# Low parts of the attention's weights in two halves, the second half later and with its own wait

**Trace summary.** How to read it: one execution, slowest core, us unless ns; L and a number is a source line. 1 busy time by engine, 2 the same in 40 slices (tenths; PEclk the granted TensorE clock), 3 DMA queues, 4 the chain that set the end, 5 groups by cost and what they waited for, 6 DMA issues and landing times.

```text
span 481.1 us, 9728 instructions
## 1 busy us (share of the span) xinstructions
PE 441.7 (92%) x3800; PEld 409.6 (85%) x3800; DVE 346.3 (72%) x678; ACT 266.4 (55%) x545; POOL 90.0 (19%) x93
## 2 busy tenths in 40 slices
PE   1799999979985999998979999999999999999997
PEld 1688778778864778887979998999999999989996
DVE  3567997998999575446787788888888888844350
ACT  4646656546554757556546556655555566644240
POOL 3370033023000436000282534000000100300000
PEclk9999999989998999999999999999999999999999
DMA  9997759584820689933553666666666654564401
GB/s 257 317 308 223 182 183 340 172 273 139 264 85 4 204 240 274 258 81 95 169 172 97 170 177 167 181 178 174 176 176 178 184 170 152 180 199 138 158 24 45
DMA packets 100498, 86.16 MB, mean 179 GB/s; under 512 B 3998, under 2 KB 93398, under 8 KB 100446
## 3 DMA queue, kind: packets, MB, share of 16 engines
q1 hardware_dynamic: 95010, 66.60, 47.9%
q0 software_dynamic: 5248, 18.88, 12.0%
q10 hardware_dynamic: 196, 0.08, 0.1%
HBM read 81.67 MB, written 2.10 MB: 174 GB/s over the span
## 4 chain that ended last, share of the span: by engine, by line
PE 49%; DVE 23%; ACT 15%; issue 11%; POOL 1%; ACTq 1%; DVEq 0%
PE pw L1064 34%; ACT whi L728 10%; DVE wlo L1527 6%; DVE cv L1955 2%; PE pw L1226 2%; DVE glo L1961 2%; DVE cv L1952 2%; PE pw L1178 2%; PE pw L1197 1%; PE pw L1160 1%; PE pw L1261 1%; DVE flags L1626 1%; PE pw L1277 1%; POOL gates L666 1%; PE pw L1101 1%
## 5 line engine op out<-in xcount | busy, mean ns | idle before, releaser
L1527 DVE TENSOR_TENSOR wlo<-raw,whi 128x2048 fp32r<-128x2048 f32 (+3 forms) x59 | 131.9, 2235 | 50.7 <-ACT whi L728 47.4
L1064 PE MATMUL pw<-xhi,wlo 128*128 128x264 f32 x360 | 112.2, 312 | 7.5 <-issue 2.8
L1064 PE MATMUL pw<-xlo,whi 128*128 128x264 f32 x360 | 103.0, 286 | 0.0
L1064 PE MATMUL pw<-xhi,whi 128*128 128x264 f32 x360 | 102.8, 285 | 0.0
L728 ACT ACTIVATE whi<-raw 128x2048 fp32r<-128x2048 f32 (+2 forms) x41 | 75.7, 1845 | 38.0 <-PE pw L1064 38.0
L1064 PE MATMUL pw<-nhi,wlo 128*128 128x264 f32 x320 | 91.6, 286 | 1.1 <-POOL nlo L707 0.8
L1064 PE MATMUL pw<-nlo,whi 128*128 128x264 f32 x320 | 90.7, 283 | 0.0
L1064 PE MATMUL pw<-nhi,whi 128*128 128x264 f32 x320 | 90.6, 283 | 0.0
L1064 PEld LDWEIGHTS pw<-xhi,wlo 128*128 128x128 f32 x360 | 68.5, 190 | 19.6 <-issue 16.0
L1064 PE MATMUL pw<-ghi,wlo 128*128 128x264 f32 x240 | 69.8, 291 | 4.6 <-issue 2.3
L1064 PEld LDWEIGHTS pw<-xlo,whi 128*128 128x128 f32 x360 | 68.7, 191 | 0.3 <-issue 0.2
(11 more groups left out here) (330 smaller groups left out, 687.8 us busy)
## 6 DMA issues: line engine op xcount, KB each, us to landing
raw<-in_w_up SPq DMA_DIRECT2D x44, 512.0 KB
raw<-in_w_in SPq DMA_DIRECT2D x10, 1024.0 KB
raw<-in_w_down SPq DMA_DIRECT2D x8, 1024.0 KB
raw<-in_w_in SPq DMA_DIRECT2D x13, 512.0 KB
raw<-in_w_out SPq DMA_DIRECT2D x4, 1024.0 KB
raw<-in_w_down SPq DMA_DIRECT2D x4, 768.0 KB
raw<-in_w_proj_a SPq DMA_DIRECT2D x4, 512.0 KB
raw<-in_w_proj_b SPq DMA_DIRECT2D x4, 512.0 KB
```

The costliest lines, as they stand in the source:

```text
L1064: ins = nc.tensor.matmul(bank[:, col:col + T], weight(w, k), x[:, chunk(k), :], start=(first and n == 0 and q == 0), stop=(last_ and n == ...
L1527: nc.vector.tensor_tensor(split_part(wlo, u, 0, n), raw_part(u, 0, n), split_part(whi, u, 0, n).bitcast(F32), ALU.subtract).then_inc(lo_do ...
```

**Old kernel.**

| what | value |
| --- | --- |
| time, median of 3 runs | 485.21 us (483.53 to 485.36) |
| the profiled execution's own time, its span | 483.15 us, 481.1 us |
| busy: PE, DVE, ACT, POOL | 441.7, 346.3, 266.4, 90.0 us |
| low parts on DVE (L1527), all units | 59 instructions, 131.9 us, 2.235 us each |
| busy from 160 to 217 us: PE, DVE, ACT | 56.71, 31.72, 36.74 us of 57 |
| chain that ended last | PE 49%, DVE 23%, ACT 15%, issue 11% |

**Task.**

```python
h = rms_norm(x, norm1)
qa, ka, va, qi, ki, wi, qb, kb, vb, ga, gb = jnp.split(h @ w_in, offsets, axis=-1)
qa = rope(rms_norm(qa.reshape(B, T, A_HEADS, HEAD_DIM), q_norm_a), pos)
...
o_a = dsa_attend(qa, qi, wi, pos, ka_all, va_all, ki_all, n_idx)   # top-k selected keys
o_b = moba_attend(qb, pos, kb_blk, vb_blk, kbar, n_blk)            # selected blocks of keys
merged = jax.nn.sigmoid(ga) * (o_a @ w_proj_a) + jax.nn.sigmoid(gb) * (o_b @ w_proj_b)
```

**Change tried.** For the units 2 to 16 the low part is made by two instructions, of the chunks 0 to 3 and 4 to 7 of both tiles. The first stays where the whole was, two half tiles before the unit; the second comes two half tiles later, at the unit's first half tile, behind the other work there. TensorE waits for the first ahead of the unit's first half tile and for the second ahead of its second half tile.

```diff
+        lo_first = sem("lo_first")
...
-                        elif i == 0:
+                        elif i == 0 and u < 2:
                             unit_ready(u)
+                        elif i == 0:
+                            pe.wait_ge(hi_done, u + 1)
+                            pe.wait_ge(lo_first, u - 1)
                         if t >= 2:
                             pe.wait_ge(in_read, t - 1)
+                    if i == 0 and h % 2 == 1:
+                        pe.wait_ge(lo_done_v, u + 1)
...
+            def lo_half(u, part):
+
+                n = UW // 2
+                if part == 0:
+                    dve.wait_ge(hi_done, u + 1)
+                ins = nc.vector.tensor_tensor(split_part(wlo, u, part * n, part * n + n), raw_part(u, part * n, part * n + n),
+                                              split_part(whi, u, part * n, part * n + n).bitcast(F32), ALU.subtract)
+                ins.then_inc(lo_done_v if part else lo_first, 1)
...
                 if h >= 2 and starts_unit(h - 2) is not None:
-                    lo(starts_unit(h - 2) + 1)
+                    u = starts_unit(h - 2) + 1
+                    if u < U_PROJ:
+                        lo_half(u, 0)
+                    else:
+                        lo(u)
+                if h >= 4 and starts_unit(h - 4) is not None and starts_unit(h - 4) + 1 < U_PROJ:
+                    lo_half(starts_unit(h - 4) + 1, 1)
```

More of the change, by code:

```diff
@@ L1351, in _ @@
                             pe.wait_ge(lo_done_v, 1)
+                        elif i == 0 and u < 2:
+                            unit_ready(u)
                         elif i == 0:
-                            unit_ready(u)
+                            pe.wait_ge(hi_done, u + 1)
+                            pe.wait_ge(lo_first, u - 1)
                         if t >= 2:
                             pe.wait_ge(in_read, t - 1)
+                    if i == 0 and h % 2 == 1:
+                        pe.wait_ge(lo_done_v, u + 1)
                     for k in range(4 * (h % 2), 4 * (h % 2) + 4):
```

**Forecast.** TensorE bounds it from 160 to 217 us, VectorE before. Late waits 7 us, slower matmuls 1 to 1.5, VectorE's stretch about 1, early units 0 to 2, summed as about 9: 494 us, 8 in 10 between 488 and 499.5.

**After the run.** Run time went up by 2.7%.

| | before | changed | ratio, 95% interval |
| --- | --- | --- | --- |
| time, median | 485.13 us (6 runs) | 498.93 us (6 runs) | 1.0269 (1.0233 to 1.0306) |
| time, median, another chip | 484.61 us (7 runs) | 496.96 us (4 runs) | 1.0287 (1.0236 to 1.0337) |
| profiled execution, its span | 483.15, 481.1 us | 496.82, 494.9 us | |
| busy: PE, DVE | 441.7, 346.3 us | 448.9, 347.3 us | |

The account below looks back on a forecast made before the run.

Parts of the forecast that it names:

- In the units 13, 14 and 15 TensorE would wait 1.3, 3.3 and 2.5 us: Second half tiles of the last units: TensorE waits for second halves made behind the normalising, 7 us together.
- Nothing behind takes these waits back.: From 160 to 217 us, with TensorE busy 56.7 of 57 us, any wait put into it is added to the end.
- Slower matmuls after a stop add 1 to 1.5 us.: Matmuls behind the new stops may run slower, as those after 102.4 us did, adding 1 to 1.5 us.
- About 1 us in VectorE's full stretch: About 84 to 146 us: a second half goes behind a 1.19 us gap it can't fill any more, about 1 us.
- 0 to 2 us for the early units.: An allowance for loss in the early units, of 0 to 2 us.
- The other side: The 2.57 us stop at 102.4 us goes and late waits are hidden: about 482 us; faster by over 0.5%: 0.09.

**Why the prediction was right in its cause and short in its size.**

The main cause of the measured 13.8 us is the place of the second half in VectorE's order. VectorE makes the low part of a unit of weights in two halves; the second stands behind the masking, normalising, rotary and score work of its half tile (only the top-8 and tie steps come behind it), TensorE's new wait for it falls due before VectorE gets there, and where TensorE is the engine that is short the wait goes into the end. With the second half in the same half tile but ahead of the other work the kernel took 484.09 us (0.9988 of before, 0.9958 to 1.0018), with both halves one behind the other in the old place 484.44 us (0.9973, 0.9944 to 1.0002).

- *In the units 13, 14 and 15 TensorE would wait 1.3, 3.3 and 2.5 us for a half pass (the subtraction that makes one half) that follows the normalising.* It waited 1.18, 3.07 and 2.27 us. With the second half late in these three units alone the kernel took 492.16 us, ratio 1.0163.
- *Nothing behind takes these waits back.* Right: from 163 to 224 us the changed kernel fell behind by 8.8 us, and stayed there. In the kernel before TensorE was busy 56.7 of the 57 us from 160 to 217 us.
- *Slower matmuls after a stop add 1 to 1.5 us.* This was meant for the units 13 to 15, and there they cost 1.6 us, behind the stop of unit 14; but it was not the same in every execution. With unit 2's low part made whole and the rest as changed they cost 2.7 us behind unit 14's stop and 1.5 behind unit 15's. With the second half late in units 13 to 15 alone, the profiled execution had the same stop of 3.06 us in unit 14 and no slow matmul behind it; its four runs lay at 489.6 and 489.9 us with a mean granted clock of 0.997 and 0.993, and at 494.5 and 495.2 us with 0.979.
- *About 1 us in VectorE's full stretch, for a gap of 1.19 us that a second half behind it can't fill.* It was 1.1 us net at its end, 0.9 us in a second profiled execution, and 0.2 us with the second half late everywhere but in units 13 to 15. But it is not the quiet place that these numbers suggest: 9.8 us of new stops stand against 10.2 us of old ones that went away, and slow matmuls come and go with them. That the gap was the reason was argued and not tested; the agreement of the sizes is in part luck.
- *0 to 2 us for the early units.* This is the step that failed: units 3 and 4 cost 3.9 us, and 2.7 us in a second profiled execution. It was allowed for and not worked out, although the trace of the kernel before had it. There VectorE ended the score steps of unit 3's first half tile at 42.9 us; a half pass of 1.2 us behind makes 44.1; TensorE began the second half tile at 42.4. That is the stop of 1.75 us; slow matmuls came on top in the first execution (1.3 us) and not in the second. A later landing of the rotary step's data looked like the cause in the trace; with unit 2's low part made whole the data landed early again, and the stop stayed at 1.68 us. The two rows of the kernel before, VectorE's and TensorE's:

```profile
42.41 0.48 DVE L1771 SCALAR_TENSOR_TENSOR pscore<-stage,wtok,pscore 128x256 f32<-128x256 f32 x1
...
42.37 0.39 PE L1064 MATMUL pw<-xhi,wlo 128*128 128x264 f32 x1
```

- *The other side: 482 us, if the stop of 2.57 us goes away and the late waits are hidden.* The first half of it is real: unit 8 began without a wait in the changed kernel. The second half isn't: the late waits stood in TensorE's own stretch.

The forecast was 494 us, from a sum of about 9 us, where the loss was 13.8 us. Its terms as they were given (7.1 us of late waits, 1 to 1.5, about 1, and 0 to 2) make 9.1 to 11.6 us, so the 9 us, and the forecast of 494 us with it, took the low end of its own sum. Measured, the terms are 8.8 (late waits with 1.6 of slow matmuls), 1.1 and 3.9.

What the stops do to TensorE's clock shows in the windows of the changed kernel (stretch, us, busy us of PE, PEld, DVE, ACT and POOL with counts, granted clock, DMA share, GB/s), around unit 10's stop and behind unit 14's:

```profile
130.00:136.00 6.00, 2.34 (x20) 2.18 (x18) 5.58 (x22) 2.96 (x8) 0.00 (x0) 0.88 0.26 89
136.00:141.00 5.00, 4.29 (x19) 4.30 (x20) 4.68 (x14) 2.26 (x6) 0.00 (x0) 0.50 0.63 183
...
196.00:200.00 4.00, 4.00 (x72) 3.37 (x75) 0.90 (x1) 0.00 (x0) 0.00 (x0) 0.57 1.04 315
```

From 130 to 136 us TensorE was busy 2.3 of 6 us and the granted clock was 0.88; from 136 to 141 us it was 0.50, that is 1.2 of 2.4 GHz. The Trainium skill, page "TensorE: Matmul & The Clock Gate", section "What's actually happening", says that the engine's clock passes a gate which halves it when the engine has been idle and opens with activity. The trace agrees on the two levels (0.50 in this stretch, 1.00 in the next one shown). But the same stop does not always cost the clock. This is the same place behind the same stop of 3.06 us in the kernel that is late for units 13 to 15 alone:

```profile
190.00:194.00 4.00, 3.99 (x84) 3.45 (x85) 1.23 (x1) 0.55 (x2) 0.85 (x1) 1.00 1.04 333
```

And these are two executions of the changed kernel itself, behind unit 3's stop (1.75 us in the first, 1.67 in the second):

```profile
45.00:49.00 4.00, 4.00 (x24) 2.99 (x22) 0.94 (x3) 0.66 (x2) 0.60 (x1) 0.61 0.62 147
...
45.00:49.00 4.00, 4.00 (x33) 3.48 (x34) 1.63 (x5) 2.03 (x6) 0.60 (x1) 1.00 0.54 126
```

The same section of the Trainium skill says that the point of the change shifts from run to run. The two executions of one kernel agree with that.

**What to carry to other kernels.**

To make a piece of work in two parts and wait for each by itself only helps if the second part's place in its engine's order comes early enough: write down, unit by unit, when the engine ends what stands ahead of it, and when the consumer will ask. Do that for every unit, since one program order meets different work in each, and a unit left to an allowance was the one that went wrong. Here a wait put into the engine that is short was paid in full (8.8 us behind 6.5 us of stops); in a stretch where another engine is short, 9.8 us of such waits mostly took the place of others and cost 1.1 us.

**What was not expected of the hardware.**

An issue of GpSimd waits for VectorE's subtraction that is running. In the kernel before, one issue of an indirect gather took twice as long as its neighbours, while VectorE made unit 2's low part in one instruction from 25.02 to 27.30 us. Timeline of the kernel before, VectorE and GpSimd:

```profile
25.02 2.28 DVE L1527 TENSOR_TENSOR wlo<-raw,whi 128x2048 fp32r<-128x2048 f32 x1
...
24.81 0.94 POOL L618 DMA_INDIRECT ring<-in_cache_idx_k,index  x1 [0.30 <-issue]
26.06 2.06 POOL L618 DMA_INDIRECT ring<-in_cache_idx_k,index  x1 [0.30 <-issue]
```

Three more issues that began inside a whole low part, at 165.70, 179.44 and 190.24 us, took 2.16, 2.40 and 2.27 us. All four ended 0.81 to 0.82 us after the pass that was running. In the changed kernel the issue at 26 us took 0.98 us, and it too ended 0.81 us after a pass, the first half from 25.02 to 26.24 us:

```profile
26.07 0.98 POOL L619 DMA_INDIRECT ring<-in_cache_idx_k,index  x1 [0.30 <-issue]
```

With the two halves directly behind one another, VectorE was at work from 24.90 to 27.25 us and the gather's issue, at 25.94, still took 0.99 us; with unit 2 made whole again it took 2.07. So the boundary between two instructions was enough to let GpSimd in. A half pass holds an issue as well: in the second profiled execution of the changed kernel one that began 0.15 us into a half pass took 1.89 us.

```profile
32.27 1.23 DVE L1541 TENSOR_TENSOR wlo<-raw,whi 128x1024 fp32r<-128x1024 f32 x1
...
32.42 1.89 POOL L619 DMA_INDIRECT ring<-in_cache_a_k,index  x1 [0.30 <-issue]
```

The Trainium skill, page "GPSIMD Engine Reference", section "1. Specifications", says that GpSimd shares its SBUF interfaces with VectorE, and names a contention with VectorE's instructions that have two SBUF inputs. A low part is one (it reads `raw` and `whi`), and these rows agree. With the first issue over sooner, the gathers behind it were issued about 1.1 us sooner, and the data of the rotary step landed 1.2 to 1.9 us later in the kernels with halves in unit 2 (36.6 to 37.3 us in place of 35.4; 35.8 with unit 2 whole). The time didn't depend on it: with unit 2 whole the kernel took 498.51 us, and 496.96 as changed on the same chip.
